# Both attentions: the turns of queries, keys and finished pairs are put behind the scores and weighted values of their step

## The chip, the cores and the metric

One core of one Trainium2 chip runs the whole program. The metric is the device time of one execution in microseconds (us). Before the change it is 2141.86 us, the median of three runs (2138.47 to 2143.80 us).

## The reference

The program is a hybrid block (convolution, gated delta rule, spatial gating, mixture of experts) and behind it two transformer layers over 512 tokens of width 1024. Each of the two layers has one causal attention of 16 heads, and only these two attentions are touched. All numbers are float32.

```
# per head, for queries t and keys s <= t
logits = (q @ k.T) * scale  (+ cum[t] - cum[s] in the first attention)
p      = exp(logits - max) / sum
o      = p @ v
```

In the first attention (Fox) the queries and keys have 65 elements per head here, since two columns of 64 + 1 carry the forget term along; in the second (MLA) they have 96. The values have 64, and a column of ones behind them gives the sum of the softmax, so a head's values are 65 wide.

## The kernel before, in words

Both attentions are made by one function, `attention` (line 2128). A head has 4 **units** (h, t), one for each block of 128 queries; unit t sees (t + 1) x 128 keys. So there are 64 units, and the function writes out by hand what each engine does in each of 71 **steps** i (`END`, line 2149). Each engine carries out its own list in order. The waits between engines are waits on a counter: a wait for a step of another engine is also a wait for all that stands before that step in the other engine's list.

In step i TensorE does, in this order (lines 2179 to 2228):

- the **head work**, where the step has any, all of it in PSUM bank 3 (`X`): the four transposes of the queries of one head (`turn_head`, line 2174) in steps with i % 4 = 3; the four of the keys of one head in steps with i % 4 = 0; the four of a finished pair of heads (line 2199) in every second step with i % 4 = 2. Before the queries' turn of a step comes the wait that frees the bank, before the keys' turn the wait until ScalarE has kept the queries, before the pair's turn the wait until VectorE has made the second head's output;
- **turn** of unit i - 3 (line 2209): 1 to 4 transposes of the exponentials, behind a wait for their exp;
- **S** of unit i (line 2219): the scores, one matmul of 128 to 512 columns (two instructions in the trace);
- **pv** of unit i - 4 (line 2227): the weighted values, t + 1 matmuls (two instructions each in the trace), behind a wait for the copy of the turned exponentials.

ScalarE does in its step i (lines 2237 to 2259): the exp of unit i (2245), then what its head work is two steps ahead (`AHEAD`): keeping the queries (`keep_q`, 2234, bank 3 to SBUF) or the finished pair (2252); then the copy pT of the turned unit i - 1 (2259). Since unit i - 1 is turned in TensorE's step i + 2, all that ScalarE does in its step i goes with TensorE's step i + 2.

VectorE does in its step i (lines 2269 to 2292): keeping the keys (`keep_k`, 2265, times a gain) in steps with i % 4 = 0; the causal mask on the last block of S (2276), the negative row maximum (2278) and, in the second attention alone, its scaling (2282); and in steps with i % 4 = 0 the reciprocal (2288) and the output of head (i - 8) / 4 (2292, "o").

A head's queries are turned in the fifth step before its first score and its keys in the fourth. With i counted from the beginning of a head (i % 4), the unit turned in TensorE's step 0 has t = 1 (2 transposes), in step 1 t = 2 (3 transposes), in step 2 t = 3 (4) and in step 3 t = 0 (1). The unit weighted in step i has the same t as the step.

Of the kernel before, what the change touches and what calls it, by code (L numbers as in the profile page):

```python
# [18 lines left out]
ACT = mybir.ActivationFunctionType  # L19
# [4 lines left out]
P = 128  # L24
# [95 lines left out]
def build(nc, D, OUT, stop=None):  # L120

    S, DM = D["x"].shape[1], D["x"].shape[2]
    T = S // P
# [16 lines left out]
    with ctx:  # L140
# [8 lines left out]
        ident = sb("ident", [P, P])  # L149
# [994 lines left out]
        dv_n = []  # L1144
# [974 lines left out]
        NHB = D["fox_b_f_2"].shape[1]  # L2119
# [8 lines left out]
        def attention(dk, q, k, v, turned_at, out_at, q_root, k_gain):  # L2128
# [12 lines left out]
            N = len(units)  # L2141
# [13 lines left out]
                ac_n += [("q", h)]  # L2155
                dv_n += [("k", h)]
            for i in range(END):
                pe_n += ([("q", q_at[i])] if i in q_at else []) + ([("k", k_at[i])] if i in k_at else []) + ([("out", out_turn_at[i])] if i in out_turn_at else [])
                pe_n += [("turn", i - TURN_LAG)] if TURN_LAG <= i < N + TURN_LAG else []
                pe_n += [("S", i)] if i < N else []  # L2160
                pe_n += [("pv", i - PV_LAG)] if PV_LAG <= i < N + PV_LAG else []
                ac_n += [("exp", i)] if i < N else []
                ac_n += ([("q", q_at[i + AHEAD])] if i + AHEAD in q_at else []) + ([("out", out_turn_at[i + AHEAD])] if i + AHEAD in out_turn_at else [])
                ac_n += [("pT", i - 1)] if 1 <= i < N + 1 else []
                dv_n += [("k", k_at[i])] if i in k_at else []
                dv_n += ([("mask", i), ("neg", i)] + ([] if q_root is None else [("scaled", i)])) if i < N else []
                dv_n += [("inv", o_at[i]), ("o", o_at[i])] if i in o_at else []
            stage(pe_n, ac_n, dv_n, ["mask0", "mask"])
            with nc.Block() as block:  # L2169
                @block.tensor  # L2170
                def _(pe):
                    def turn_head(b, x, h, name):
                        for t in range(T):
                            last = nc.tensor.transpose(b[0:dk, t * P:(t + 1) * P], x[:, t, h, :], ident[:, :])
                        PE.done(last, name)
                    for h in range(2):
                        turn_head(first_banks[h][0], q, h, ("q", h))
                        turn_head(first_banks[h][1], k, h, ("k", h))
                    for i in range(END):
                        if i in q_at:  # L2180
                            if q_at[i] >= 5 and q_at[i] % 2:
                                pe.wait_ge(AC.sem, AC.value(("out", (q_at[i] - 5) // 2)))
                            else:
                                AC.wait(pe, ("q", 0))
                            if q_at[i] > 2:
                                pe.wait_ge(DV.sem, DV.value(("k", q_at[i] - 1)))
                            turn_head(X, q, q_at[i], ("q", q_at[i]))
                        if i in k_at:
                            pe.wait_ge(AC.sem, AC.value(("q", k_at[i])))
                            turn_head(X, k, k_at[i], ("k", k_at[i]))  # L2190
                        if i in out_turn_at:
                            p = out_turn_at[i]
                            DV.wait(pe, ("o", 2 * p + 1))
                            if 2 * p + 4 < NHB:
                                pe.wait_ge(DV.sem, DV.value(("k", 2 * p + 4)))
                            else:
                                AC.wait(pe, ("out", p - 1))
                            for t in range(T):
                                last = nc.tensor.transpose(X[:, t * P:(t + 1) * P], o_pair[:, t, :], ident[:, :])
                            PE.done(last, ("out", p))  # L2200
                        if TURN_LAG <= i < N + TURN_LAG:
                            j = i - TURN_LAG
                            AC.wait(pe, ("exp", j))
                            if j >= 2:
                                AC.wait(pe, ("pT", j - 2))
                            if j == 1:
                                DV.wait(pe, ("k", 1))
                            for s in range(units[j][1] + 1):
                                last = nc.tensor.transpose(bank[4 + j % 2][:, s * P:(s + 1) * P], sx[j % 4][:, s * P:(s + 1) * P], ident[:, :])
                            PE.done(last, ("turn", j))  # L2210
                        if i < N:
                            h, t = units[i]
                            if t == 0:
                                AC.wait(pe, ("q", h))
                                DV.wait(pe, ("k", h))
                            if i >= N_S:
                                AC.wait(pe, ("exp", i - N_S))
                            qT, kT = turned[h % TURNED_HEADS]
                            PE.done(nc.tensor.matmul(bank[i % N_S][:, 0:(t + 1) * P], qT[:, t * P:(t + 1) * P], kT[:, 0:(t + 1) * P], start=True, stop=True), ("S", i))  # L2219
                        if PV_LAG <= i < N + PV_LAG:  # L2220
                            j = i - PV_LAG
                            h, t = units[j]
                            AC.wait(pe, ("pT", j))
                            if t == 0 and h >= 2:
                                DV.wait(pe, ("o", h - 2))
                            for s in range(t + 1):
                                last = nc.tensor.matmul(bank[6 + h % 2][:, t * DVO:(t + 1) * DVO], pT[j % 2][:, s, :], v[:, s, h, :], start=(s == 0), stop=(s == t))  # L2227
                            PE.done(last, ("pv", j))

                @block.scalar  # L2230
                def _(act):
                    def keep_q(b, h):
                        PE.wait(act, ("q", h))
                        AC.done(nc.scalar.activation(turned[h % TURNED_HEADS][0], b[0:dk, :], ACT.Copy), ("q", h))
                    for h in range(2):
                        keep_q(first_banks[h][0], h)
                    for i in range(END):
                        if i < N:
                            h, t = units[i]
                            n = (t + 1) * P  # L2240
                            DV.wait(act, ("neg" if q_root is None else "scaled", i))
                            if i >= 4:
                                PE.wait(act, ("turn", i - 4))
                            at = t * NHB + h
                            AC.done(nc.scalar.activation(sx[i % 4][:, 0:n], bank[i % N_S][:, 0:n], ACT.Exp, bias=mx[:, i:i + 1],  # L2245
                                                         scale=1.0 if q_root is None else q_root[:, at:at + 1]), ("exp", i))
                        if i + AHEAD in q_at:
                            keep_q(X, q_at[i + AHEAD])
                        if i + AHEAD in out_turn_at:
                            p = out_turn_at[i + AHEAD]  # L2250
                            PE.wait(act, ("out", p))
                            AC.done(nc.scalar.activation(outT[:, p, :], X[:, :], ACT.Copy), ("out", p))
                        if 1 <= i < N + 1:
                            j = i - 1
                            n = units[j][1] + 1
                            PE.wait(act, ("turn", j))
                            if j >= 2:
                                PE.wait(act, ("pv", j - 2))
                            AC.done(nc.scalar.activation(pT[j % 2][:, 0:n, :], bank[4 + j % 2][:, 0:n * P].rearrange("p (s n) -> p s n", s=n), ACT.Copy), ("pT", j))

                @block.vector
                def _(dve):
# [4 lines left out]
                        keep_k(first_banks[h][1], h)  # L2267
                    PO.wait(dve, "mask")
                    for i in range(END):
                        if i in k_at:  # L2270
                            keep_k(X, k_at[i])
                        if i < N:
                            h, t = units[i]
                            d = bank[i % N_S][:, t * P:(t + 1) * P]
# [4 lines left out]
                            if q_root is not None:  # L2279
                                at = t * NHB + h  # L2280
                                DV.wait(dve, ("neg", i))
                                DV.done(nc.vector.tensor_tensor(mx[:, i:i + 1], mx[:, i:i + 1], q_root[:, at:at + 1], ALU.mult), ("scaled", i))  # L2282
                        if i in o_at:
                            h = o_at[i]
                            sums = T4(bank[6 + h % 2][:, 0:T * DVO], DVO)
# [668 lines left out]
```

## Time and profile before

| what | value |
|---|---|
| median of the runs | 2141.86 us |
| the profiled execution | 2138.05 us, span 2135.8 us |
| TensorE busy over the span | 2048.0 us, 96% |
| VectorE, ScalarE busy | 995.8 us (47%), 464.4 us (22%) |
| granted TensorE clock, mean | 0.983 |
| the first attention in the span | 1245.3 to 1352.9 us |
| the second attention in the span | 1739.1 to 1850.9 us |

A row of the timeline gives the start in us from the beginning of the span, the duration in us, the engine, the line, the operation with what it writes and reads, and the number of instructions that it merges. In brackets at its end stands how long the engine had been idle before it, and what released it. PEld is TensorE's load of the stationary operand. Durations of neighbours overlap on an engine, so what an instruction costs the engine is the distance from its start to the next one's start.

### The profile page before, as it was taken

What the parts mean: (1) busy time and instruction counts of PE and PEld (TensorE: products, weight loads), DVE (VectorE), ACT (ScalarE), POOL (GpSimd) and SP (SyncE); (2) the same over time, 40 slices, a digit from 0 to 9 for tenths busy, and PEclk for the clock granted to TensorE, in tenths of its full rate; (3) what the DMA queues carried; (4) which work ended last, traced back from release to release, by engine and by line L of the source; (5) the groups of instructions that cost most, each with busy time, mean ns of one, the idle gap of its engine ahead of it and who ended that gap; (6) DMA issues with size and microseconds to landing.
All of it is one profiled execution on the core that took longest, in us unless ns stands there. A gap on an engine that the chain in (4) does not pass through costs nothing. (4 is left out here: it accounts for less than half of the span.)

```text
span 2135.8 us, 20381 instructions
## 1 busy us (share of the span) xinstructions
PE 2048.0 (96%) x7558; PEld 1138.2 (53%) x7558; DVE 995.8 (47%) x1776; ACT 464.4 (22%) x1006; POOL 270.2 (13%) x348
## 2 busy tenths in 40 slices
PE   8999999999999999999899999999998999999995
PEld 4444444578874445444445468554445568644442
DVE  2445544567673124333544656253344467433333
ACT  1111111022341001100331146220004446420000
POOL 1000000011011000433100000003321000003333
PEclk9999999999999999999999999999999999999998
DMA  5223365510022124799536920138993220045996
GB/s 180 90 97 128 123 250 201 185 51 1 1 79 94 60 85 157 277 408 393 222 130 206 323 109 2 47 137 339 403 388 119 84 79 2 3 157 195 375 373 250
DMA packets 122468, 363.29 MB, mean 170 GB/s; under 512 B 27580, under 2 KB 30936, under 8 KB 109824
## 3 DMA queue, kind: packets, MB, share of 16 engines
q1 hardware_dynamic: 76816, 174.13, 23.0%
q10 hardware_dynamic: 30432, 157.30, 18.8%
q0 software_dynamic: 15120, 30.53, 4.1%
q8 instruction: 63, 1.03, 0.2%
q14 instruction: 37, 0.30, 0.0%
HBM read 335.60 MB, written 43.52 MB: 178 GB/s over the span
## 5 line engine op out<-in xcount | busy, mean ns | idle before, releaser
L1605 PE MATMUL bank<-ring,work 128*128 128x512 f32 x768 | 344.3, 602 | 3.3 <-DVE work L1621 3.3
L1605 PEld LDWEIGHTS bank<-ring,work 128*128 128x128 f32 x768 | 144.5, 193 | 169.1 <-issue 169.1
L1904 POOL DMA_INDIRECT work<-x_rows,small x168 | 169.2, 1007 | 271.4 <-DVE work L1869 203.0
L1616 PE MATMUL bank<-ring_halves,work 128*128 128x512 f32 x384 | 172.8, 593 | 4.0 <-DVE work L1630 4.0
L423 PE MATMUL bank<-featT,ring 128*128 128x512 f32 x384 | 170.4, 597 | 3.8 <-DMA ring<-in_w_in 3.8
L1333 PE MATMUL bank<-ring,work 128*128 128x512 f32 x384 | 168.1, 597 | 2.9 <-PEq L2169 1.9
L2394 PE MATMUL bank<-ring,featT 128*128 128x512 f32 x384 | 168.8, 601 | 1.6 <-DVE small L2483 1.6
L1627 DVE TENSOR_TENSOR work<-work,bank 128x256 f32<-128x256 f32 x48 | 20.2, 421 | 284.1 <-ACT work L1624 284.1
L2394 PEld LDWEIGHTS bank<-ring,featT 128*128 128x128 f32 x384 | 73.7, 193 | 93.7 <-issue 91.9
L1616 PEld LDWEIGHTS bank<-ring_halves,work 128*128 128x128 f32 x384 | 72.7, 190 | 95.1 <-issue 95.1
L1333 PEld LDWEIGHTS bank<-ring,work 128*128 128x128 f32 x384 | 72.9, 192 | 92.0 <-issue 92.0
L423 PEld LDWEIGHTS bank<-featT,ring 128*128 128x128 f32 x384 | 71.8, 192 | 85.8 <-issue 81.9
L522 PE MATMUL bank<-ring,featT 128*128 128x512 f32 x256 | 110.4, 593 | 0.9 <-PEq L405 0.9
L1624 ACT ACTIVATE work<-bank 128x256 f32<-128x256 f32 x48 | 18.4, 383 | 416.7 <-PE bank L1605 416.7
L2227 PEld LDWEIGHTS bank<-work,featT 128*128 128x128 f32 x640 | 88.5, 191 | 24.9 <-issue 14.4
L2219 PE MATMUL bank<-work 65*128 65x128 f32 (+7 forms) x256 | 90.6, 438 | 0.1
L2227 PE MATMUL bank<-work,featT 128*128 128x65 f32 x640 | 85.9, 265 | 0.1
L1869 DVE STREAM_TRANSPOSE work<-work 128x1024 f32<-128x1024 f32 x42 | 85.1, 2025 | 0.0
L1050 PE MATMUL bank<-ring,featT 128*128 128x512 f32 x192 | 83.3, 593 | 1.0 <-PEq L801 1.0
L522 PEld LDWEIGHTS bank<-ring,featT 128*128 128x128 f32 x256 | 48.5, 190 | 61.5 <-issue 61.4
L279 DVE SCALAR_TENSOR_TENSOR ring_halves<-ring_halves,ismall 128x1024 f32<-128x1024 f32 x48 | 61.6, 1283 | 31.9 <-DMA ring_halves<-in_w_ada 28.2
L2245 ACT ACTIVATE featT<-bank,small 128x128 f32<-128x128 f32 (+3 forms) x128 | 73.2, 572 | 5.0 <-DVE small L2282 2.4
(443 smaller groups left out, 2780.8 us busy)
## 6 DMA issues: line engine op xcount, KB each, us to landing
ring<-in_w_in SPq DMA_DIRECT2D x16, 2048.0 KB, 11.8
ring<-in_moe_w_gate ACTq DMA_DIRECT2D x28, 1024.0 KB, 6.4
ring<-in_moe_w_up ACTq DMA_DIRECT2D x28, 1024.0 KB, 8.8
ring_halves<-in_moe_w_down ACTq DMA_DIRECT2D x28, 1024.0 KB, 9.6
ring_halves<-in_w_ada SPq DMA_DIRECT2D x48, 512.0 KB, 6.9
y_rows<-work ACTq DMA_DIRECT2D x48, 512.0 KB, 9.9
ring<-in_expert_w_gate ACTq DMA_DIRECT2D x14, 1024.0 KB, 7.9
ring<-in_expert_w_up ACTq DMA_DIRECT2D x14, 1024.0 KB, 11.1
```

Source lines behind the costliest of these rows:

```text
L423: last = nc.tensor.matmul(bank[b % 4][:, :], w[:, k, (b % 4) * P:(b % 4 + 1) * P], featT[:, k, :], start=(k == 0), stop=(k == KD - 1))
L522: last = nc.tensor.matmul(uv_bank(j)[:, :], featT[:, k, t * P:(t + 1) * P], w[:, k, :], start=(k == 0), stop=(k == KD - 1))
L1050: last = nc.tensor.matmul(zg_bank(j)[:, :], featT[:, k, t * P:(t + 1) * P], w[:, k, :], start=(k == 0), stop=(k == KD - 1))
L1333: last = nc.tensor.matmul(bank[j % 4][:, :], outT[:, k, t * P:(t + 1) * P], w[:, k, :], start=(k == 0), stop=(k == KD - 1))
L1605: last = nc.tensor.matmul(gu_sum[par], xgT[par][:, k, :], w_gu[par][:, k, :, :], start=(k == 0), stop=(k == KD - 1))
L1616: last = nc.tensor.matmul(bank[5 + h][:, :], hT[par][:, k, :], w_dn[par][:, k, span(h)], start=(k == 0), stop=(k == KF - 1))
L1869: nc.vector.transpose(xgT[par].rearrange("p k (s b) -> p s k b", s=NQ), xg[par].rearrange("p (s a k) -> p s k a", s=NQ, k=KD)).then_inc(M_ ...
L1904: nc.gpsimd.indirect_dma_start(out=xg[par][:, s * QD:(s + 1) * QD], out_offset=None, in_=x_quarters, in_offset=bass.IndirectOffsetOnAxis(a ...
L2219: PE.done(nc.tensor.matmul(bank[i % N_S][:, 0:(t + 1) * P], qT[:, t * P:(t + 1) * P], kT[:, 0:(t + 1) * P], start=True, stop=True), ("S", i))
L2227: last = nc.tensor.matmul(bank[6 + h % 2][:, t * DVO:(t + 1) * DVO], pT[j % 2][:, s, :], v[:, s, h, :], start=(s == 0), stop=(s == t))
L2245: AC.done(nc.scalar.activation(sx[i % 4][:, 0:n], bank[i % N_S][:, 0:n], ACT.Exp, bias=mx[:, i:i + 1], scale=1.0 if q_root is None else q_ ...
L2394: last = nc.tensor.matmul(f_bank(j)[:, :], featT[:, k, t * P:(t + 1) * P], w[:, k, :], start=(k == 0), stop=(k == KD - 1))
```

## The change

The head work of a step goes to the step's end on all three engines, and the lists of names that number the steps follow. TensorE's step: turn, S, pv, then the queries', keys' or pair's turn. ScalarE's step: exp, pT, then keeping queries or pair. VectorE's step: mask, maximum (scaling), then keeping the keys, then reciprocal and output. No instruction is added or removed, the waits in front of each one are the same, and no transfer is touched.

```diff
             for i in range(END):
-                pe_n += ([("q", q_at[i])] if i in q_at else []) + ([("k", k_at[i])] if i in k_at else []) + ([("out", out_turn_at[i])] if i in out_turn_at else [])
                 pe_n += [("turn", i - TURN_LAG)] if TURN_LAG <= i < N + TURN_LAG else []
                 pe_n += [("S", i)] if i < N else []
                 pe_n += [("pv", i - PV_LAG)] if PV_LAG <= i < N + PV_LAG else []
+                pe_n += ([("q", q_at[i])] if i in q_at else []) + ([("k", k_at[i])] if i in k_at else []) + ([("out", out_turn_at[i])] if i in out_turn_at else [])
                 ac_n += [("exp", i)] if i < N else []
+                ac_n += [("pT", i - 1)] if 1 <= i < N + 1 else []
                 ac_n += ([("q", q_at[i + AHEAD])] if i + AHEAD in q_at else []) + ([("out", out_turn_at[i + AHEAD])] if i + AHEAD in out_turn_at else [])
-                ac_n += [("pT", i - 1)] if 1 <= i < N + 1 else []
+                dv_n += ([("mask", i), ("neg", i)] + ([] if q_root is None else [("scaled", i)])) if i < N else []
                 dv_n += [("k", k_at[i])] if i in k_at else []
-                dv_n += ([("mask", i), ("neg", i)] + ([] if q_root is None else [("scaled", i)])) if i < N else []
...
                     for i in range(END):
-                        if i in q_at:
...
-                            turn_head(X, q, q_at[i], ("q", q_at[i]))
-                        if i in k_at:
-                            pe.wait_ge(AC.sem, AC.value(("q", k_at[i])))
-                            turn_head(X, k, k_at[i], ("k", k_at[i]))
-                        if i in out_turn_at:
...
                             PE.done(last, ("pv", j))
+                        if i in q_at:
+                            if q_at[i] >= 5 and q_at[i] % 2:
+                                pe.wait_ge(AC.sem, AC.value(("out", (q_at[i] - 5) // 2)))
+                            else:
+                                AC.wait(pe, ("q", 0))
+                            if q_at[i] > 2:
+                                pe.wait_ge(DV.sem, DV.value(("k", q_at[i] - 1)))
+                            turn_head(X, q, q_at[i], ("q", q_at[i]))
+                        if i in k_at:
+                            pe.wait_ge(AC.sem, AC.value(("q", k_at[i])))
+                            turn_head(X, k, k_at[i], ("k", k_at[i]))
+                        if i in out_turn_at:
+                            p = out_turn_at[i]
+                            DV.wait(pe, ("o", 2 * p + 1))
...
@@ ScalarE
-                        if i + AHEAD in q_at:
-                            keep_q(X, q_at[i + AHEAD])
-                        if i + AHEAD in out_turn_at:
...
                             AC.done(nc.scalar.activation(pT[j % 2][:, 0:n, :], bank[4 + j % 2][:, 0:n * P].rearrange("p (s n) -> p s n", s=n), ACT.Copy), ("pT", j))
+                        if i + AHEAD in q_at:
+                            keep_q(X, q_at[i + AHEAD])
+                        if i + AHEAD in out_turn_at:
...
@@ VectorE
-                        if i in k_at:
-                            keep_k(X, k_at[i])
                         if i < N:
...
                                 DV.done(nc.vector.tensor_tensor(mx[:, i:i + 1], mx[:, i:i + 1], q_root[:, at:at + 1], ALU.mult), ("scaled", i))
+                        if i in k_at:
+                            keep_k(X, k_at[i])
                         if i in o_at:
```

## Rows read from the trace of the kernel before

**Rows 1.** Busy time by stretch: the two attentions. PEclk is the granted clock.

```profile
core 0: us, PE busy (x) PEld busy (x) DVE busy (x) ACT busy (x) POOL busy (x), PEclk, DMA share, GB/s
1245.30:1352.90 107.60, 105.13 (x768) 90.03 (x768) 67.77 (x176) 65.04 (x152) 0.47 (x2) 1.00 0.06 21
1739.10:1850.90 111.80, 107.76 (x769) 92.44 (x770) 77.89 (x240) 72.14 (x153) 0.52 (x3) 0.97 0.08 28
```

**Rows 2.** Waits, first from 1245 to 1345, then in the second attention: us, times, longest.

```profile
PEld bank L2199 <- DVE featT L2292: 1.7, 6, 0.3
...
PEld bank L2199 <- DVE featT L2292: 4.0, 8, 0.9
```

**Rows 3.** Timeline of TensorE, first attention, two heads in mid-stage.

```profile
1288.92 0.60 PE L2174 MATMUL bank<-ident,work 128*65 128x128 f32 x4
1289.36 0.38 PE L2209 MATMUL bank<-ident,featT 128*128 128x128 f32 x2
1289.58 0.39 PE L2219 MATMUL bank<-work 65*128 65x128 f32 x2
...
1289.98 0.49 PE L2209 MATMUL bank<-ident,featT 128*128 128x128 f32 x3
...
1290.74 0.56 PE L2227 MATMUL bank<-work,featT 128*128 128x65 f32 x4
1291.45 0.66 PE L2199 MATMUL bank<-ident,featT 128*128 128x128 f32 x4
1291.94 0.60 PE L2209 MATMUL bank<-ident,featT 128*128 128x128 f32 x4
...
1293.64 0.60 PE L2174 MATMUL bank<-ident,work 128*65 128x128 f32 x4
1294.08 0.27 PE L2209 MATMUL bank<-ident,featT 128*128 128x128 f32 x1
...
1295.89 0.60 PE L2174 MATMUL bank<-ident,work 128*65 128x128 f32 x4
...
1302.06 0.60 PE L2174 MATMUL bank<-ident,work 128*65 128x128 f32 x4
```

**Rows 4.** Timeline of VectorE and ScalarE in the same stretch.

```profile
1289.57 0.75 DVE L2265 TENSOR_SCALAR work<-bank,small 65x512 f32<-65x512 f32 x1 [0.26 <-PE bank L2174]
...
1290.76 0.17 DVE L2288 RECIPROCAL small<-bank 128x4 f32<-128x4 f32 x1
...
1290.97 0.42 DVE L2292 TENSOR_TENSOR featT<-bank,small 128x256 f32<-128x256 f32 x1
...
1294.28 0.59 ACT L2234 ACTIVATE work<-bank 65x512 f32<-65x512 f32 x1 [0.69 <-PE bank L2174]
...
1294.77 0.26 ACT L2259 ACTIVATE featT<-bank 128x128 f32<-128x128 f32 x1
1294.93 0.57 ACT L2245 ACTIVATE featT<-bank,small 128x384 f32<-128x384 f32 x1
```

**Rows 5.** Timeline of the second attention: an exp of 384 and three keys' turns.

```profile
1784.39 0.66 ACT L2245 ACTIVATE featT<-bank,small 128x384 f32<-128x384 f32 x1
...
1785.35 0.60 PE L2174 MATMUL bank<-ident,work 128*96 128x128 f32 x4
...
1792.51 0.60 PE L2174 MATMUL bank<-ident,work 128*96 128x128 f32 x4
...
1798.68 0.60 PE L2174 MATMUL bank<-ident,work 128*96 128x128 f32 x4
```

**Rows 6.** Timeline of the beginning of the first attention, then of the second.

```profile
1248.60 0.37 ACT L2245 ACTIVATE featT<-bank,small 128x128 f32<-128x128 f32 x1 [1.16 <-DVE small L2278]
...
1249.63 0.58 ACT L2234 ACTIVATE work<-bank 65x512 f32<-65x512 f32 x1
...
1250.27 0.65 PE L2174 MATMUL bank<-ident,work 128*65 128x128 f32 x4
...
1744.34 0.46 ACT L2245 ACTIVATE featT<-bank,small 128x128 f32<-128x128 f32 x1 [1.77 <-DVE small L2282]
```

**Rows 7.** Busy time by stretch: just behind the second attention.

```profile
1851.00:1853.00 2.00, 2.00 (x3) 0.76 (x3) 0.00 (x0) 0.86 (x1) 1.42 (x9) 0.50 0.60 42
```

More of the change, by code:

```diff
@@ L2179, in _ @@
                     for i in range(END):
-                        if i in q_at:
[L2181 to L2186, printed above, removed]
-                            turn_head(X, q, q_at[i], ("q", q_at[i]))
-                        if i in k_at:
-                            pe.wait_ge(AC.sem, AC.value(("q", k_at[i])))
-                            turn_head(X, k, k_at[i], ("k", k_at[i]))
-                        if i in out_turn_at:
[L2192 to L2200, printed above, removed]
                         if TURN_LAG <= i < N + TURN_LAG:
@@ L2228, in _ @@
                             PE.done(last, ("pv", j))
+                        if i in q_at:
[12 more added lines that the diff above has]
+                            DV.wait(pe, ("o", 2 * p + 1))
+                            if 2 * p + 4 < NHB:
+                                pe.wait_ge(DV.sem, DV.value(("k", 2 * p + 4)))
+                            else:
+                                AC.wait(pe, ("out", p - 1))
+                            for t in range(T):
+                                last = nc.tensor.transpose(X[:, t * P:(t + 1) * P], o_pair[:, t, :], ident[:, :])
+                            PE.done(last, ("out", p))
                 @block.scalar
@@ L2246, in _ @@
                                                          scale=1.0 if q_root is None else q_root[:, at:at + 1]), ("exp", i))
-                        if i + AHEAD in q_at:
-                            keep_q(X, q_at[i + AHEAD])
-                        if i + AHEAD in out_turn_at:
-                            p = out_turn_at[i + AHEAD]
-                            PE.wait(act, ("out", p))
-                            AC.done(nc.scalar.activation(outT[:, p, :], X[:, :], ACT.Copy), ("out", p))
                         if 1 <= i < N + 1:
@@ L2259, in _ @@
                             AC.done(nc.scalar.activation(pT[j % 2][:, 0:n, :], bank[4 + j % 2][:, 0:n * P].rearrange("p (s n) -> p s n", s=n), ACT.Copy), ("pT", j))
+                        if i + AHEAD in q_at:
+                            keep_q(X, q_at[i + AHEAD])
+                        if i + AHEAD in out_turn_at:
+                            p = out_turn_at[i + AHEAD]
+                            PE.wait(act, ("out", p))
+                            AC.done(nc.scalar.activation(outT[:, p, :], X[:, :], ACT.Copy), ("out", p))
                 @block.vector
```

## The prediction

> **What bounds the kernel now.** I read the busy times by stretch first, to see which engine sets the pace where the change acts; then the waits, to see what TensorE still loses there; then the timeline of two heads in each attention, to see how tight each wait is.
>
> In both attentions TensorE has hardly an idle moment: 105.1 busy of 107.6 us and 107.8 of 111.8, with VectorE at 67.8 and 77.9 and ScalarE at 65.0 and 72.1 us [rows 1]. So the time is the sum of TensorE's instructions plus its few gaps, and an instruction elsewhere matters only where TensorE comes to wait for it. The one wait that comes back is in front of the pair's turn: TensorE stands until VectorE has made the output of the second head, 6 times with 1.7 us in all in the middle of the first attention, 8 times with 4.0 us in the second [rows 2].
>
> Its place is seen in the timeline. In step i % 4 = 1 the last thing is the pv of unit 1 at 1290.74; it occupies TensorE for 4 x 0.11 = 0.43 us, so the pair's turn could start at 1291.17 and starts at 1291.45 [rows 3]. VectorE's output ran from 1290.97 to 1291.39, behind keeping the keys (from 1289.57, 0.75 us) and the mask and maximum of a unit [rows 4]. The four transposes then take 0.49 us to the next turn's start, where four without a wait take 0.44 (1293.64 to 1294.08, 1288.92 to 1289.36) [rows 3]: a wait also costs some 0.05 us of refilling, because the stationary operand is loaded only after it.
>
> The price per pair can be had without following the gap. From one keys' turn to the next a head with a pair's turn takes 6.97 us (1288.92 to 1295.89), one without 6.17 (to 1302.06) [rows 3]. The difference 0.80, less 0.44 for the four transposes, leaves 0.36 us lost per pair. In the second attention it is 7.16 against 6.17 [rows 5]: 0.99 - 0.44 = 0.55 us per pair, since VectorE also scales each maximum there.
>
> **What the change takes away.** The pair's turn moves behind turn, S and pv of unit 2, which keep TensorE busy for what separates 1291.94 from the queries' turn at 1293.64, 1.70 us [rows 3]. Its wait had been 0.28 us short. VectorE's output comes later than now, as the keys are turned later (below), but by less than 1 us; so the gap closes wholly. Six pairs pay the full price, since they meet a head with keys to keep; the seventh has none (keys end with step 56, its turn is in step 62) and I give it 0.1 and 0.3 us: for the second attention 4.0 - 6 x 0.48 - 0.9 for the eighth leaves 0.25 [rows 2], 0.48 being 0.55 less refill, rounded. The eighth is at the very end, where nothing stands that could cover it, before or after. Gain: 6 x 0.36 + 0.1 = 2.3 us and 6 x 0.55 + 0.3 = 3.6 us, 5.9 us in all.
>
> **What the change makes late.** Now the queries' turn, the dearest wait, for I find that what is late next is ScalarE. Before, the queries were turned first in step 3 and ScalarE kept them while TensorE did 1.8 us of S and pv; the keys' turn followed a whole step later. After, the queries' turn is the last thing of step 3 and the keys' turn the last of step 0. Between them stand only turn of 2, S of 128 and pv of unit 0: 1288.92 to 1289.98 is 1.06 us with the keys' turn, so 0.62 without [rows 3]. Let q be the start of the queries' turn.
>
> The keys' turn could start at q + 0.44 + 0.62 = q + 1.06. It waits for the kept queries. ScalarE starts on them 0.64 us after the turn's start (1293.64 to 1294.28 [rows 3, 4]), takes 0.59, and the release takes 0.06: 1249.63 + 0.58 = 1250.21 against the keys' turn at 1250.27 [rows 6], the one place where this very wait binds today. That makes q + 1.29. TensorE stands 0.23 us, and refilling makes it 0.28.
>
> Right behind it stands turn of unit 2 in step 1, which waits for the exp of 384. On ScalarE this exp now stands behind keeping the queries (it is the exp of the following ScalarE step), where before it ran more than a microsecond ahead of its need. Keeping the queries occupies ScalarE for 0.49 us (1294.28 to 1294.77), not for its full 0.59, as neighbours overlap by 0.10 [rows 4]. The exp of 384 takes 0.57 us in the first attention and 0.66 in the second [rows 4, 5]. So it is ready at q + 0.64 + 0.49 + 0.57 + 0.06 = q + 1.76, or q + 1.85. TensorE gets there, after the late keys' turn, at q + 1.29 + 0.05 + 0.44 = q + 1.78. In the first attention the exp is hidden by the stall before it, and a head pays 0.28 us. In the second it adds 0.07, and 0.05 of refilling: 0.40 us. (Without the wait of the keys' turn, at q + 1.50, the exp would bind at nearly the same place: two chains through one ScalarE instruction.)
>
> Queries and keys are turned inside the loop for heads 2 to 15, so 14 times: 14 x 0.28 = 3.9 and 14 x 0.40 = 5.6 us. At the beginning of the first attention the queries of head 2 now fill the time until the first exp is done; the first turn will wait instead, from about 1248.68 until 1248.60 + 0.37 + 0.06 = 1249.03 [rows 6], while today's own wait of some 0.2 us there (the keys' turn at 1250.27) goes. I take +0.2 us. In the second attention the first exp ends at 1744.80 [rows 6], just as TensorE is done with the first scores: 0.
>
> **What stays covered.** Keeping the keys moves behind a mask and a maximum; it is needed three steps later. The output then is ready some 1.6 us (0.75 + 0.17 + 0.42 and their distances [rows 4]) after the keys' turn ends, and the pair's turn is two steps away. Keeping the pair comes before the exp of 256 and the copy pT of unit 0 on ScalarE; the former is needed a step later, the latter after it. The copy pT of unit 1 stands behind the exp of 384 and its pv stands behind a turn of 3 and an S of 256 that are delayed as well. No queue of a transfer is touched.
>
> **The sum.** -5.9 + 3.9 + 5.6 + 0.2 = +3.8 us, on the profiled execution's 2138.05 us: 2141.9. The median of the runs is 3.8 us above that execution, so for the median 2141.86 + 3.8 = 2145.7 us. About 0.3%, 6.4 us, is what a measurement of this kernel can tell from no change. This is below it: a small loss that cannot be told from none.
>
> On refilling: this case's rows show 0.05 us more for four transposes behind a wait. The Trainium skill (TensorE: Matmul & The Clock Gate, "Step-by-step: what each phase is for") says that TensorE can pull loads of the stationary operand ahead of running matmuls. By that rule the load would be hidden at a new wait for the keys' turn too, and the 28 new waits would be 1.4 us cheaper, the 12 removed ones 0.6 us: a sum of +3.0 instead of +3.8. I go by the rows, where the load itself sat idle until the output was made [rows 2].
>
> **The rivals.**
>
> *ScalarE is fast enough (chance 0.13).* If both chains hide, only the gain is left: -5.9 + 0.2 = -5.7 us, 2136.2. For it speaks that ScalarE is busy only 60% of the stretch [rows 1]. Against it, that the keys' wait already binds once today with a shorter distance of the same kind [rows 6], and that it would need the kept queries 0.23 us sooner than rows give.
>
> *ScalarE does not overlap behind keeping the queries (0.14).* The exp comes after another engine's wait and a copy of other operands, a neighbourhood that no row shows. If it started only when the queries are kept, with 0.04 us between, it would be ready at q + 0.64 + 0.59 + 0.04 + 0.57 + 0.06 = q + 1.90, or 1.99, against TensorE at q + 1.50. With refilling that is 0.45 and 0.54 us a head: 14 x 0.99 - 5.9 + 0.2 = +8.2 us, 2150.1. It becomes slower than the bound of 6.4 us as soon as the two stalls of a head in both attentions sum to 12.1 / 14 = 0.86 us, where I have 0.68. The overlap of 0.10 in the rows speaks against it.
>
> *The clock (0.08).* The granted clock is 1.00, the 2.4 GHz level, through the first attention, and 0.50, 1.2 GHz, just behind the second, where TensorE had idled at its end [rows 1, 7]. A shift of a few us could bring such a stretch to the first attention's end too, or take away the second's. The 2.0 us of that row, with TensorE busy at half speed throughout, cost 1.0 us, and the stretch may reach beyond it; I allow 2 us for each end, 2141.7 to 2149.7.
>
> **Chances and range.** The forecast of a small loss has 0.65; its own range is 2143 to 2148.5, from stalls of 0.23 to 0.34 in the first attention and refilling left out or doubled. The first rival ends at 2136 and the second at 2150. The runs before differ by 5 us among themselves. The range that holds 8 in 10 goes from 2138.5 to 2150.5. Faster by over 0.3% needs the first rival and a stretch of clock: 0.05. Slower by over 0.3% is the second rival and the upper end of the forecast with a clock stretch: 0.22. Within: 0.73.
>
> **What would show it.** In the profile after, the wait of the pair's turn for line 2292 is gone but for the last one of each attention. New are 28 waits of the keys' turn (2174) for ScalarE's line 2234, about 0.23 us each, and in the second attention waits of line 2209 for line 2245, under 0.1 us. A head takes 6.45 us without and 6.89 with a pair's turn in the first attention, 6.57 and 7.01 in the second. TensorE's busy time does not change. The prediction is wrong if ScalarE's exp of 384 starts later than 0.5 us after keeping the queries, if keeping the queries starts later than 0.64 us after its turn, or if the output gets late behind VectorE's new order and the pair's turn waits again.

## The result, and the profile after

The changed kernel takes 2145.32 us (median of 20 runs, 2141.59 to 2148.52) against 2140.25 us (20 runs, 2136.03 to 2143.80) on the same chips. The ratio is 1.0023, its 95% interval 1.0017 to 1.0029: slower by 3.6 to 6.2 us, 4.9 us by the ratio itself. That is below the 0.3% (6.4 us) named in the prediction, but with twenty runs of each kernel the whole interval lies above no change, so this small loss can be told from none. The forecast was +3.8 us. That it also named 2145.7 us for the median, 0.4 us from the measured one, is in part luck: it started from 2141.86 us for the kernel before, whose median over 20 runs is 2140.25.

The attentions themselves can be read much more sharply than the runs. From the start of the first queries' turn to the start of the last pair's turn the first attention took 106.24 us (1245.31 to 1351.55) and takes 108.54 (1246.40 to 1354.94); the second took 109.85 (1739.17 to 1849.02) and takes 111.87 (1745.57 to 1857.44). That is +2.30 and +2.02, +4.3 us in all. A second execution of each kernel gave 106.24 and 109.81, 108.55 and 111.88. The rows of these ends, first before and then after:

```profile
1245.31 1.93 PE L2174 MATMUL bank<-ident,work 128*65 128x128 f32 x16 [0.95 <-PEq L2354]
1351.55 0.66 PE L2199 MATMUL bank<-ident,featT 128*128 128x128 f32 x4 [0.73 <-DVE featT L2292]
1739.17 3.62 PE L2174 MATMUL bank<-ident,work 128*96 128x128 f32 x16 [4.94 <-PEq L2613]
1849.02 0.66 PE L2199 MATMUL bank<-ident,featT 128*128 128x128 f32 x4 [0.73 <-DVE featT L2292]
...
1246.40 1.93 PE L2174 MATMUL bank<-ident,work 128*65 128x128 f32 x16 [0.95 <-PEq L2354]
1354.94 0.66 PE L2227 MATMUL bank<-ident,featT 128*128 128x128 f32 x4 [0.73 <-DVE featT L2292]
...
1857.44 0.66 PE L2227 MATMUL bank<-ident,featT 128*128 128x128 f32 x4 [0.73 <-DVE featT L2292]
```

First the waits of the loads of TensorE's stationary operand after the change, of the first attention and then of the second (us, times, longest):

```profile
PEld bank L2174 <- ACT work L2234: 2.9, 14, 0.2
...
PEld bank L2188 <- ACT featT L2245: 0.8, 1, 0.8
```

```profile
PEld bank L2188 <- ACT featT L2245: 3.1, 15, 0.7
PEld bank L2174 <- ACT work L2234: 2.9, 14, 0.2
...
PEld bank L2227 <- DVE featT L2292: 0.9, 1, 0.9
```

The pair's turn is line 2227 now; its wait for VectorE [rows 2] is there once in each attention, at the very end. In its place stand 14 waits of the keys' turn (2174) for ScalarE's keeping of the queries (2234) in each attention, and in the second 14 more of the turn (2188 now) for the exp (2245). The fifteenth, 0.7 us, and the single one of the first attention are the first turn, which waits for the first exp. Before, each attention already had one wait of the keys' turn for ScalarE at its beginning, and the wait of the first turn has taken its place:

```profile
PEld bank L2174 <- ACT work L2234: 0.8, 1, 0.8
...
PEld bank L2174 <- ACT work L2234: 0.7, 1, 0.7
```

The timeline of one head of the first attention, where [rows 3] and [rows 4] showed the old order:

```profile
1290.93 0.60 PE L2174 MATMUL bank<-ident,work 128*65 128x128 f32 x4
...
1291.37 0.38 PE L2188 MATMUL bank<-ident,featT 128*128 128x128 f32 x2
...
1291.57 0.59 ACT L2234 ACTIVATE work<-bank 65x512 f32<-65x512 f32 x1 [1.86 <-PE bank L2174]
1291.59 0.39 PE L2198 MATMUL bank<-work 65*128 65x128 f32 x2
...
1291.81 0.33 PE L2206 MATMUL bank<-work,featT 128*128 128x65 f32 x2
...
1292.06 0.57 ACT L2245 ACTIVATE featT<-bank,small 128x384 f32<-128x384 f32 x1
1292.21 0.41 PEld L2174 LDWEIGHTS bank<-ident,work 128*65 128x65 f32 x4 [0.21 <-ACT work L2234]
1292.22 0.65 PE L2174 MATMUL bank<-ident,work 128*65 128x128 f32 x4
...
1292.68 0.31 PEld L2188 LDWEIGHTS bank<-ident,featT 128*128 128x128 f32 x3
1292.70 0.53 PE L2188 MATMUL bank<-ident,featT 128*128 128x128 f32 x3
...
1293.07 0.60 PE L2198 MATMUL bank<-work 65*128 65x256 f32 x2
...
1295.60 0.61 PE L2227 MATMUL bank<-ident,featT 128*128 128x128 f32 x4
```

The queries' turn starts at 1290.93, ScalarE begins to keep them 0.64 us later and ends at 1292.16, and the keys' turn starts at 1292.22, 1.29 us after the queries'. Without the wait it would have started behind pv at about 1291.99 (1.06 us after the queries', by the distances of [rows 3]). And the exp, 0.49 us behind keeping the queries, ends at 1292.63; the load for the turn of unit 2 starts at 1292.68, just in time for TensorE but 0.02 us ahead of its matmul where it is usually 0.1. The pair's turn has no idle time before it: it follows pv 0.61 us after that one's start at 1294.99.

The same place in the second attention. The exp takes 0.66 us there, and a second wait opens behind the keys' turn:

```profile
1787.33 0.64 PE L2174 MATMUL bank<-ident,work 128*96 128x128 f32 x4
...
1793.75 0.66 ACT L2245 ACTIVATE featT<-bank,small 128x384 f32<-128x384 f32 x1
1793.90 0.39 PEld L2174 LDWEIGHTS bank<-ident,work 128*96 128x96 f32 x4 [0.21 <-ACT work L2234]
1793.90 0.64 PE L2174 MATMUL bank<-ident,work 128*96 128x128 f32 x4
...
1794.46 0.31 PEld L2188 LDWEIGHTS bank<-ident,featT 128*128 128x128 f32 x3 [0.17 <-ACT featT L2245]
1794.46 0.55 PE L2188 MATMUL bank<-ident,featT 128*128 128x128 f32 x3
...
1800.92 0.64 PE L2174 MATMUL bank<-ident,work 128*96 128x128 f32 x4
```

From one keys' turn to the next a head with a pair takes 7.02 us here (1793.90 to 1800.92), one without 6.57 (from 1787.33), against 7.16 and 6.17 before [rows 5]. In the first attention it is 6.92 and 6.49 against 6.97 and 6.17 [rows 3]: a pair's head gets a little shorter, every other head clearly longer.

Busy times by stretch, where [rows 1] stood for before:

```profile
1246.40:1356.00 109.60, 107.18 (x768) 90.25 (x768) 69.15 (x176) 64.54 (x152) 0.45 (x2) 1.00 0.06 20
1745.50:1859.00 113.50, 110.62 (x768) 91.99 (x768) 79.14 (x240) 70.68 (x152) 0.50 (x2) 0.98 0.07 27
```

Between the same two ends as above TensorE's busy time is 106.52 and 109.96 us, where it was 104.47 and 106.82: it rose by 2.05 and 3.14 us. That is no more work, as the instructions are the same. A matmul's modelled end reaches beyond the next one's start, so most of a short stall shows as busy (here the pv from 1291.81 is given an end at 1292.14, and the delayed keys' turn starts at 1292.22). The stall is seen whole in the rows of PEld.

### The profile page after: what moved, and what is told of

It reads as the page before. It is cut to its first block and busy times, and to the rows that moved or that the text cites. A ratio compares the mean times of both kernels' runs of the same rounds, so it can differ in the third digit from the quotient of the medians.

```text
span 2146.2 us, 20381 instructions
## 1 busy us (share of the span) xinstructions
PE 2057.5 (96%) x7558; PEld 1140.4 (53%) x7558; DVE 998.2 (47%) x1776; ACT 463.0 (22%) x1006; POOL 271.9 (13%) x348
```

## The experiments

All ratios are against the kernel before on the same chip, and the change of the two attentions (first queries' turn to last pair's turn, as above) comes from each one's profiled execution. What the change and seven further versions gave:

| version | ratio (95%) | attentions, us: first, second, sum | forecast |
|---|---|---|---|
| the change | 1.0023 (1.0017 to 1.0029) | +2.30, +2.02, +4.32 | +3.8 |
| pair_between | 0.9976 (0.9964 to 0.9987) | -2.31, -3.03, -5.34 | -5.4 |
| output_first | 0.9971 (0.9957 to 0.9986) | -2.31, -3.74, -6.05 | -5.9 |
| pair_alone | 1.0008 (0.9997 to 1.0020) | +3.12, +1.66, +4.78 | +5.0 |
| exp_first | 1.0000 (0.9989 to 1.0011) | +1.80, +0.34, +2.14 | +1.9 |
| keys_later | 1.0067 (1.0053 to 1.0081) | +8.39, +8.06, +16.45 | +16 |
| exp_first_keys_later | 0.9966 (0.9954 to 0.9978) | -2.14, -3.68, -5.82 | -5.7 |
| pair_ahead | 1.0028 (1.0018 to 1.0038) | +4.94, +4.23, +9.17 | +8.8 |

**Is the gain the gap in front of the pair's turn, and can it be had alone?** Three versions of the kernel before, each with queries and keys left ahead.

pair_between:

```diff
                 pe_n += [("turn", i - TURN_LAG)] if TURN_LAG <= i < N + TURN_LAG else []
+                pe_n += [("out", out_turn_at[i])] if i in out_turn_at else []
                 pe_n += [("S", i)] if i < N else []
...
                             PE.done(last, ("turn", j))
+                        if i in out_turn_at:
+                            p = out_turn_at[i]
```

> From the kernel before; queries and keys stay ahead, only the pair's turn moves, to the place between turn and S of its step, and ScalarE keeps the pair behind pT. My theory (the gain is the closed gap in front of the pair's turn, the loss comes from the turned queries alone): the four transposes of turn take 0.44 us, the gap was 0.28 us in the first attention and 0.47 in the second, so nothing and about 0.03 us remain; against the kernel before -2.3 and -3.1 us, -5.4 us in all, ratio 0.9975, and no waits for line keep_q. Rival (any later place of the pair's turn only passes the stall on, to the queries' turn one step later, which waits for the kept pair): 6 waits per attention, ratio 1.000 or more.

Measured -5.34 us in the attentions, the ratio 0.9976. The rows show no wait for VectorE but the last, and none for the kept pair. The rival is out: a later place of the pair's turn costs nothing as long as the kept pair is ready for the next queries' turn. In the second attention a head with a pair takes 6.72 us, against 6.60 in output_first below: the pair's turn is still just late there, with its load 0.01 us ahead of its matmul (1787.92 and 1787.93), and six times 0.12 us is the difference between -3.03 and -3.74.

output_first, on VectorE alone:

```diff
                         if i in k_at:
                             keep_k(X, k_at[i])
+                        if i in o_at:
+                            h = o_at[i]
...
                         if i < N:
                             h, t = units[i]
                             d = bank[i % N_S][:, t * P:(t + 1) * P]
...
-                        if i in o_at:
-                            h = o_at[i]
```

> From the kernel before, with VectorE's list alone changed: reciprocal and output of a head stand between keeping the keys and mask and maximum. My theory (the gap is VectorE's order, nothing else): the output is ready 0.53 us earlier in the first attention and 0.72 in the second, both more than the gap of 0.28 and 0.47, so the gap closes and the gain of the change comes without its loss: -5.9 us, ratio 0.9972. Rival (VectorE's lateness only moves, the mask and maximum of unit 0 come 0.6 us later and ScalarE or TensorE wait for them): ratio 1.000 or above, with waits of the scores or of the turn for the exp of 128.

Measured -6.05 us, the ratio 0.9971. VectorE's lateness did move, as the rival said: in the first attention ScalarE's exps now wait 15 times for a maximum, 5.4 us in all, where before it was twice, 1.5 us. But TensorE waits for none of these exps, so they cost nothing. In the timeline of VectorE and TensorE the output comes first and the mask behind it, and the pair's turn stands at its natural place, 0.39 us behind the start of pv:

```profile
1292.13 0.42 DVE L2281 TENSOR_TENSOR featT<-bank,small 128x256 f32<-128x256 f32 x1
...
1292.44 0.56 PE L2227 MATMUL bank<-work,featT 128*128 128x65 f32 x4
1292.47 0.29 DVE L2286 TENSOR_TENSOR bank<-bank,featT 128x128 f32<-128x128 f32 x1
...
1292.83 0.61 PE L2199 MATMUL bank<-ident,featT 128*128 128x128 f32 x4
```

pair_alone is one part of the change done alone:

```diff
+                pe_n += [("out", out_turn_at[i])] if i in out_turn_at else []   # behind pv; queries and keys stay first
```

> From the kernel before; only the pair's turn moves behind pv (with ScalarE keeping it behind pT), queries and keys stay first in their steps. My theory: the gap closes (-5.9 us), but the queries' turn, now right behind the pair's, waits for ScalarE to keep the pair: 0.64 + 0.60 + 0.06 = 1.30 us after the pair's turn starts where it could start after 0.44, so 0.86 + 0.05 us for 6 pairs in each attention, +10.9 us; net +5.0 us, ratio 1.0023. If instead the pair's move were the harmless half of the change, -5.9 us, ratio 0.9972.

Measured +4.78 us in the attentions. The gap is gone, and each of the six queries' turns behind a pair's turn waits for the kept pair. Waits of TensorE and of its loads, first attention:

```profile
PE bank L2176 <- ACT work L2261: 4.1, 6, 0.7
...
PEld bank L2176 <- ACT work L2261: 5.5, 6, 0.9
```

So this half of the change, taken alone, costs more than it gives; the change avoids that by moving the queries behind as well, which leaves 2.26 us between the pair's turn and the next queries' turn (1295.60 to 1297.86). The runs moved less than the attentions (1.0008), of which more below.

**Are there two waits behind one ScalarE instruction?** Three versions of the changed kernel.

exp_first:

```diff
                 ac_n += [("exp", i)] if i < N else []
+                ac_n += [("q", q_at[i + 1])] if i + 1 in q_at else []
                 ac_n += [("pT", i - 1)] if 1 <= i < N + 1 else []
-                ac_n += ([("q", q_at[i + AHEAD])] if i + AHEAD in q_at else []) + ...
```

> From the changed kernel, with ScalarE's list alone changed: it does the exp of 384 before it keeps the queries. My theory (two waits per head, both behind one ScalarE instruction): the wait of turn for the exp goes, that of the keys' turn stays at 0.23 us, so a head loses 0.28 us in both attentions where it lost 0.32 and 0.41: -0.6 and -1.8 us against the changed kernel, +1.9 us against the kernel before, ratio 1.0009. Rival (the exp decides all of the loss): the ratio falls to 0.9972.

Measured 0.5 us less than the change in the first attention and 1.7 less in the second, +2.14 us against the kernel before. The waits for the exp are gone but for the first turn's; those of the keys' turn are as many as in the changed kernel, 14 in each attention, with one of 0.4 us in the second. Waits of the loads, second attention:

```profile
PEld bank L2175 <- ACT work L2235: 3.2, 14, 0.4
PEld bank L2189 <- ACT featT L2246: 0.9, 1, 0.9
```

keys_later:

```diff
-            k_at = {T * (h - 1): h for h in range(2, NHB)}
+            k_at = {T * (h - 1) + 1: h for h in range(2, NHB)}
```

> From the changed kernel; the keys' turn stands one step later (end of the steps with i % 4 = 1), so that the kept queries are long ready for it. My theory (the exp of 384 stands behind keeping the queries and binds as soon as the keys' turn no longer covers it): TensorE reaches the turn of unit 2 at 1.06 us after the queries' turn starts and the exp is ready at 1.76 (second attention 1.85), a stall of 0.75 and 0.84 us with refilling where it was 0.32 and 0.41: +12 us against the changed kernel, +16 us against the kernel before, ratio 1.0077. Rival (the wait of the keys' turn is the cause of the loss): without it the ratio falls to 0.9972 to 0.998.

Measured +16.45 us. To give the keys' turn more time made the loss nearly four times as large, as the exp was the next thing behind the same instruction and the keys' turn had covered it. The wait is now before the turn of unit 2:

```profile
1292.05 0.59 ACT L2234 ACTIVATE work<-bank 65x512 f32<-65x512 f32 x1 [1.86 <-PE bank L2174]
...
1292.54 0.57 ACT L2245 ACTIVATE featT<-bank,small 128x384 f32<-128x384 f32 x1
1293.16 0.31 PEld L2188 LDWEIGHTS bank<-ident,featT 128*128 128x128 f32 x3 [0.68 <-ACT featT L2245]
```

exp_first_keys_later joins the last two edits.

> From the changed kernel, both repairs: ScalarE does the exp of 384 before it keeps the queries, and the keys are turned one step later. My theory (both waits stand behind keeping the queries, and nothing else is lost): no wait in the middle of an attention, a head takes 6.17 us and 6.61 with a pair; against the kernel before -5.9 us and +0.2 at the first exp, -5.7 us, ratio 0.9973. Rival (the head work behind costs in itself, by load or refilling): ratio above 0.999.

Measured -5.82 us, the ratio 0.9966. Two repairs of which one alone gives back 2.2 us and the other alone loses 12 give back 10 together. It is level with output_first, which changes one engine's order in the kernel before: the ratios are 0.9966 and 0.9971 with overlapping intervals, and the attentions of output_first are 0.2 us shorter.

**Do gain and loss add?** pair_ahead is the changed kernel with the pair's turn first again:

```diff
+                pe_n += [("out", out_turn_at[i])] if i in out_turn_at else []
                 pe_n += [("turn", i - TURN_LAG)] if TURN_LAG <= i < N + TURN_LAG else []
                 pe_n += [("S", i)] if i < N else []
                 pe_n += [("pv", i - PV_LAG)] if PV_LAG <= i < N + PV_LAG else []
                 pe_n += ([("q", q_at[i])] if i in q_at else []) + ([("k", k_at[i])] if i in k_at else [])
```

> From the changed kernel, with the pair's turn back ahead of turn and ScalarE keeping the pair before pT; queries and keys stay behind. My theory (gain and loss are separate and add): the gap in front of the pair's turn comes back, since the output is made 2.83 us after step 0's start and the turn would come at 2.56: about 0.38 us with refilling for six pairs of the first attention and 0.31 in the second, +4.5 us against the changed kernel, +8.8 us against the kernel before, ratio 1.0041. Rival (the later schedule leaves VectorE time, the gap doesn't come back): the ratio stays at 1.0023.

Measured +9.17 us. The six waits for VectorE are back in the first attention beside the fourteen for ScalarE:

```profile
PEld bank L2176 <- ACT work L2236: 2.9, 14, 0.2
PEld bank L2190 <- DVE featT L2294: 2.0, 6, 0.3
```

**What do the runs vary by?** Four kernels were profiled once more, unchanged.

> The kernel before, unchanged, profiled a second time. My theory (what varies between executions is the clock outside the attentions, and the attentions are as long each time): 106.24 and 109.85 us from the first queries' turn to the last pair's turn, within 0.2 us; the rest of the span may differ by some us. Rival (the attentions vary by as much as the program does): differences of 1 us and more.

> The changed kernel, profiled a second time: attentions 108.54 and 111.87 us again; the rest of the span was 1925.8 us the first time, 6 us over that of before. If that was the clock in that execution, it comes back nearer to 1920.

> The kernel with the pair alone behind, profiled a second time: attentions 109.36 and 111.51 us again; the rest of the span, 1917.0 us the first time, tells whether a short rest belongs to this kernel or to that execution.

> The kernel with queries and keys behind and the pair ahead, profiled a second time. Its attentions were 9.2 us longer than before, its runs only 6 us. If the attentions again take 111.18 and 114.08 us and the rest of the span is again short (first time 1918.8 us against 1919.7 before and 1925.8 with the change), the difference lies outside the attentions; whether it is the kernel's or the execution's shows in how much the rest moves between the two executions.

Attentions and the rest of the span (span less both attentions), in the two executions of each:

| kernel | attentions, sum | rest of the span |
|---|---|---|
| before | 216.09, 216.05 | 1919.7, 1923.9 |
| the change | 220.41, 220.43 | 1925.8, 1922.1 |
| pair_alone | 220.87, 220.90 | 1917.0, 1916.4 |
| pair_ahead | 225.26, 225.25 | 1918.8, 1918.5 |

The attentions repeat to 0.05 us. The rest differs by 4 us between two executions of one kernel. Part of it is the clock: over the whole span the granted clock was 0.9827 and 0.9818 in the two of before, which is 2.1 us more of lost full-clock time. For the change the rest of 1925.8 us was that execution's. In pair_alone and pair_ahead it is short both times, by some 3 to 5 us against the mean of before, and in these two the +4.78 and +9.17 us of the attentions lie above the intervals of their runs.

The granted clock of the runs accounts for most of that. Each run has its span and its granted clock on record. The span times the clock is an estimate of the time at the full clock, good where TensorE is hardly ever idle. By it the 12 runs of pair_alone are 4.8 us longer than the 33 of before on their chip, and the 9 of pair_ahead 8.7 us longer than 15, near the attentions' 4.8 and 9.2. What a run lost to the clock was 36.2 us against 39.0, and 37.2 against 39.9. In all seven versions this estimate is within 1.2 us of the change of the attentions. Why these kernels' runs were granted a little more clock is not shown; it may be chance, as single runs of before range from 0.979 to 0.983.

## Why the prediction came true, by its steps

**The gap and its price.** Forecast -2.3 and -3.6 us, if it closes wholly. output_first took away the gap on TensorE and nothing else there: -2.31 and -3.74. The reading of the price from the distance of the keys' turns, 0.36 and 0.55 us per pair, held: a head with a pair takes 6.61 and 6.60 us in output_first, against 6.97 and 7.16.

**The wait of the keys' turn.** Forecast 1.29 us from the queries' turn to the keys', measured 1.29 (1290.93 to 1292.22). exp_first, where only this wait is left, loses 2.14 + 5.82 = 7.96 us against exp_first_keys_later, where it is gone: 0.284 us for each of 28, the forecast was 0.28.

**The exp.** Second attention: forecast 0.40 us a head, and 6.57 and 7.01 us for a head; measured 6.57 and 7.02. First attention: forecast as hidden with 0.02 us to spare, 6.45 and 6.89; measured 6.49 and 6.92. This step missed by a small term. The exp was ready when forecast, and TensorE's turn did start in time, but the load of its stationary operand, which is the exp's own output, could not run ahead as it usually does by 0.1 us, and the three transposes took 0.37 us where they take 0.33 (1289.98 to 1290.31 before). Over 14 heads that is the 0.5 us between the forecast +1.8 and the measured +2.30 of the first attention (0.036 us each); exp_first gave just these 0.50 us back. A result that is ready just in time can cost part of the refilling though no wait is shown. In the second attention the wait shows as 0.17 us of idle load where under 0.1 was forecast, since the forecast counted from the matmul and the load usually runs ahead of it.

**The beginning.** Forecast +0.2 us in the first attention and 0 in the second, for the first turn's wait less today's wait of the keys' turn. exp_first_keys_later, which has this beginning and no other new wait, is 0.17 and 0.06 us longer than output_first, which has the old beginning.

**Refilling.** The rows' 0.05 us was the right choice: the keys' turn behind its wait takes 0.48 us to the next start, where 0.44 is usual. The Trainium skill (TensorE: Matmul & The Clock Gate, "Step-by-step: what each phase is for") says that loads can be pulled ahead of matmuls that are still running. At these waits the trace shows no such gain: the load of the keys' turn sat idle for 0.21 us and its matmul followed 0.01 us behind it. Its operand, the keys, had long been there. What it waited for was bank 3, into which the turn writes, and the load stood behind that wait together with its matmul.

**The rivals.** ScalarE was not fast enough, though busy for 59% of the stretch. The exp did overlap keeping the queries by 0.10 us (1291.57 to 1292.06), so the second rival's +8.2 us did not come. The clock moved the rest of the program by some us in either direction, but not at the places named: after the change it is 1.00 to the end of the first attention, and the stretch at 0.50 still stands behind the second (1860 to 1862 us). Over the change's 20 runs the mean granted clock was 0.9814, over the 33 and the 15 runs of before 0.9818 and 0.9813.

**What was said of TensorE's busy time** was wrong: it was to stay, and it rose by 2.05 and 3.14 us with the stalls, as shown above.

The result of the runs, +3.6 to +6.2 us, holds both the forecast of +3.8 and the attentions' +4.3.

## What to carry to other kernels

Before moving an instruction behind others on an engine that sets the pace, follow its result one engine further: here the keys' turn waited for one copy on ScalarE and an exp stood behind that copy in ScalarE's list, and moving the copy's source later made both late, at a price that is the sum of start distances already in the trace. Look also for who makes the waited-for thing late; the same 6 us were to be had by swapping two neighbours on VectorE, with TensorE untouched. And where two waits stand behind the same instruction, mending one alone may make matters worse, since it was covering the other.

## What the runs showed of the hardware that was not expected

- A stage of some 110 us on three engines repeated to 0.05 us between executions and chips, while the whole program, 20 times as long, varied by 10 us (pair_between: 2129.4 to 2139.6 us). A stage's own length in one profile told these versions apart better than the runs did.
- Stalls of 0.2 us on TensorE showed mostly as busy time, since matmuls are modelled with ends that overlap their followers. Against exp_first_keys_later, which has no such stalls, the changed kernel's attentions are 4.44 and 5.70 us longer and its TensorE is busy for 3.46 and 4.65 us more. The stalls stood whole only in the rows of the load of the stationary operand.
- A load of the stationary operand whose data were long there did not run ahead while the bank that its matmul writes was not free: 0.21 us idle at each of the 28 keys' turns.
